# Where and how 64 table casts and the first weight and expert loads are issued in a fused encoder layer

**Profiler page.** One profiled execution on the slowest core, in us unless ns is written; L12 is line 12 of the kernel. 1 busy time (PEld: TensorE's weight loads), 2 busy tenths in 40 slices (PEclk: granted clock), 3 DMA queues, 4 the chain that ended last, 5 costly groups with the idle time before them and its releaser, 6 DMA issues.

```text
span 3367.8 us, 51449 instructions; the slowest of 8 cores (3325.3 to 3367.8 us)
## 1 busy us (share of the span) xinstructions
PE 2872.1 (85%) x15665; PEld 1499.4 (45%) x15665; DVE 2170.6 (64%) x6477; ACT 1299.0 (39%) x2135; POOL 97.8 (3%) x183
## 2 busy tenths in 40 slices
PE   4979995665464639999999999999999999999998
PEld 2543334443353415455544455454555445444443
DVE  4644555559696957887768888875787664333334
ACT  2759994433342422222224432223442222431114
POOL 1000000000000000000000000000000000000000
PEclk7989998787676769999999999999999999999999
DMA  8758698445998996656666566666566566555551
GB/s 141 136 89 132 94 143 127 76 126 154 173 199 185 184 260 205 202 190 230 211 208 191 183 232 198 206 214 189 191 216 206 178 196 218 167 188 194 188 188 69
DMA packets 236010, 595.61 MB, mean 177 GB/s; under 512 B 14304, under 2 KB 159200, under 8 KB 212576
## 3 DMA queue, kind: packets, MB, share of 16 engines
q1 hardware_dynamic: 208816, 423.03, 39.8%
q0 software_dynamic: 26928, 169.29, 25.7%
HBM read 569.01 MB, written 175.18 MB: 221 GB/s over the span
## 4 chain that ended last, share of the span: by engine, by line
PE 55%; DMA 14%; DVE 13%; ACT 8%; issue 6%; another core or an unknown queue 3%; SPq 1%; DVEq 0%; POOL 0%; ACTq 0%; POOLq 0%
PE p_all L887 21%; PE p_all L878 20%; ACT s_arena L938 7%; DMA s_arena<-u 7%; DVE s_arena L1151 7%; PE p_all L860 5%; PE p_all L660 3%; DMA s_arena<-x 2%; DMA s_arena<-rden 2%; DMA s_arena<-w_ukv 1%; PE p_all L909 1%; PE p_all L775 1%; DMA gmat<-s_arena 1%; DMA rden<-s_arena 1%
## 5 line engine op out<-in xcount | busy, mean ns | idle before, releaser
L938 ACT ACTIVATE s_arena<-p_all 128x512 bf16<-128x512 f32 (+9 forms) x1728 | 1084.8, 731 | 1865.9 <-PE p_all L878 1308.4
L1151 DVE TENSOR_TENSOR s_arena<-s_arena 128x1024 bf16<-128x1024 bf16 (+9 forms) x1800 | 981.5, 578 | 625.3 <-ACT s_arena L938 517.5
L878 PE MATMUL p_all<-s_arena 128*128 128x512 bf16 x4096 | 976.7, 382 | 26.1 <-DMA s_arena<-u 25.9
L887 PE MATMUL p_all<-s_arena 128*128 128x512 bf16 x4096 | 967.7, 380 | 0.0
L878 PEld LDWEIGHTS p_all<-s_arena 128*128 128x128 bf16 x4096 | 401.0, 99 | 515.6 <-issue 50.6
L887 PEld LDWEIGHTS p_all<-s_arena 128*128 128x128 bf16 x4096 | 406.0, 99 | 439.9 <-issue 2.3
L1151 DVE TENSOR_TENSOR s_arena<-s_arena,p_all 128x512 f32<-128x512 f32 x544 | 369.8, 684 | 213.8 <-PE p_all L887 211.8
L860 PE MATMUL p_all<-s_arena 128*128 128x128 bf16 x2048 | 282.7, 295 | 121.8 <-DVE s_arena L1151 106.8
L860 PEld LDWEIGHTS p_all<-s_arena 128*128 128x128 bf16 x2048 | 225.9, 117 | 187.6 <-issue 148.9
L1250 DVE RECIPROCAL s_arena<-p_all 64x512 f32<-64x512 f32 x32 | 107.4, 3356 | 112.6 <-PE p_all L723 112.6
L712 PE MATMUL p_all<-s_arena 96*128 96x512 bf16 x512 | 154.8, 384 | 1.6 <-ACT s_arena L938 1.6
(11 more groups left out here) (107 smaller groups left out, 1522.9 us busy)
## 6 DMA issues: line engine op xcount, KB each, us to landing
s_arena<-u SPq DMA_DIRECT2D x256, 512.0 KB, 5.9
s_arena<-v SPq DMA_DIRECT2D x64, 2048.0 KB, 9.3
gmat<-s_arena POOLq DMA_DIRECT2D x64, 1024.0 KB, 6.6
s_arena<-gmat SPq DMA_DIRECT2D x64, 1024.0 KB, 12.0
u<-peer_u POOLq DMA_DIRECT2D x32, 1024.0 KB, 15.8
v<-peer_v POOLq DMA_DIRECT2D x32, 1024.0 KB, 25.3
s_arena<-x SPq DMA_DIRECT2D x32, 512.0 KB, 8.8
scores<-s_arena SPq DMA_DIRECT2D x16, 1024.0 KB, 13.4
```

Of the source, the lines that this page charges most:

```text
L878: ins = h.matmul(pt, lhsT=Ub[q % 3][:, k % 2, c * 128:(c + 1) * 128], rhs=XT[:, :, c, :], start=c == 0, stop=c == 7)
L887: ins = h.matmul(pt, lhsT=Wb[gc % 2][:, c, t * 128:(t + 1) * 128], rhs=Vb[gc % 2][:, c, cg * 512:(cg + 1) * 512], start=c == 0, stop=c == 7)
L938: return h.activation(out=out, in_=in_, func=func, **kw)
L1151: return h.tensor_tensor(out=out, in0=in0, in1=in1, op=op)
```

**Timings so far.**

| | before |
|---|---|
| time, median of 3 runs | 3363.07 us (3358.37 to 3402.44) |
| the profiled execution | 3369.32 us, span 3367.8 us on core 5 |
| spans of the 8 cores | 3325.3 to 3367.8 us, granted clock 0.924 to 0.935 |
| PE / DVE / ACT / POOL busy | 2872.1 / 2170.6 / 1299.0 / 97.8 us |
| DMA | 595.61 MB, 177 GB/s; software queue 169.29 MB, 26928 packets |

**Reference program.**

```python
h = x
hn = rms_norm(h, g_mix)
c_q, c_kv, k_r, q_d, k_d, v_d = split(hn @ w_in)              # w_in 1024 x 2208
q, kv = rms_norm(c_q) @ w_uq, rms_norm(c_kv) @ w_ukv          # 384 x 768, 256 x 1024
o_mla = softmax attention over all 2048 keys, 8 heads
o_dil = softmax attention in three dilated windows, 8 heads
h = h + concat(rms_norm(o_mla), rms_norm(o_dil)) @ w_out
# experts: 8 heads, each chooses 16 of 16384 by two top-16 lists of 128 keys
q = (rms_norm(h) @ w_q).reshape(T, 8, 2, 64)
s1, s2 = q[:, :, 0] @ keys1, q[:, :, 1] @ keys2
top, eidx = top_k of all sums of the two top-16 lists
g = softmax(top)
a = gelu(einsum('td,thkd->thk', xn, u_tab[eidx]))
h = h + einsum('thk,thkd->td', g * a, v_tab[eidx])
h = h + sigmoid(rms_norm(h) @ w_gate) * (p @ w_proj)
return rms_norm(h, g_final)
```

**Modification.**

- A cast has its rows in another order, so that each row of 1024 elements is a packet of its own (`b` outermost, 4 rows apart), and has its own semaphore by chunk of v. The 64 casts are dealt 10 / 22 / 0 / 18 / 14 over projection, full attention, dilated attention, mixing and the first 14 chunks of the experts.
- `XT` and the first three u buffers are loaded in the mixing at `it == 9`, once the 32 casts of u are done, and the first v at `it == 12`, in two halves. `gffn` moves in SBUF to make room.
- In the experts the order of issue is u first; v in two halves at ticks 0 and 4, the gates at tick 2.
- `w_in`, `w_uq` and `w_ukv` come as plain f32 loads on SyncE's queue into space of their own, where GpSimd's queue cast them on the way; the multiplications by the gains on DVE now read f32 and write bf16.

```diff
+    w_in_f = at(44032, 70656, F32).rearrange("p (c n) -> p c n", n=IN_W)
+    w_uq_f = at(114688, 9216, F32).rearrange("p (c n) -> p c n", n=768)
+    w_ukv_f = at(123904, 8192, F32).rearrange("p (c n) -> p c n", n=1024)
...
-    gffn = at(192000, 4096, F32)
+    gffn = at(134144, 4096, F32)
...
+    def vcast(c):
+        return "vcastf" if c == 0 else "vcastb" if c < 9 else f"vcast{c % 4}"
...
# SyncE
-        load_xt(0)
-        load_xt(1)
+        for g, (c0, c1) in enumerate(PROJ):
+            sig(f"w_in{g}", 16).then_inc(h.dma_start(out=w_in_f[:, :, c0:c1], in_=w_in_d[:, c0:c1].rearrange("(c p) n -> p c n", p=128)), 0)
+            if g < 2:
+                load_xt(g)
+        sig("w_uq", 16).then_inc(h.dma_start(out=w_uq_f, in_=...), 0)
+        sig("w_ukv", 16).then_inc(h.dma_start(out=w_ukv_f, in_=...), 0)
...
+        def load_v(gc, half):
+            if half == 0 and gc >= 2:
+                e.wait_ge(sig("yp"), (gc - 2, 7))
+            if half == 0:
+                e.wait_ge(sig(vcast(gc % 16), 16), 17 + 32 if 1 <= gc % 16 < 9 else 32 + 2 * (gc % 16) + 1)
+            sig(f"v{gc % 2}", 16).then_inc(h.dma_start(out=Vb[gc % 2][:, 4 * half:4 * half + 4, :],
+                                                       in_=v16_v[gc % 16, :, 4 * half:4 * half + 4, :]), (gc, half))
...
# in SyncE's loop over the tiles of the mixing
+            if it == 9:
+                e.wait_ge(sig("ucast", 16), 31)
+                load_xT(0)
+                for q in range(3):
+                    load_u(q)
+            if it == 12:
+                load_v(0, 0)
+                load_v(0, 1)
...
-        e.wait_ge_n(sig("uv16", 16), 1024)
-        load_xT(0)
-        for q in range(3):
-            load_u(q)
         mixing_done(e)
         load_g(0)
         load_h(0)
...
-                if k == 0:
-                    load_v(gc)
-                    if gc % 16 < 15:
-                        load_g(gc + 1)
                 if k % 2 == 0 and gc * 4 + k // 2 >= 1 and gc * 4 + k // 2 + 2 < 64 * NB:
                     load_u(gc * 4 + k // 2 + 2)
+                if k % 4 == 0 and gc:
+                    load_v(gc, k // 4)
+                if k == 2 and gc % 16 < 15:
+                    load_g(gc + 1)
...
# GpSimd
-            h.dma_start(out=dst[rs, :], in_=src[rs, :]).then_inc(sig("uv16", 16).sem, 16)
+            done = sig("ucast", 16) if k < 32 else sig(vcast((k - 32) // 2), 16)
+            done.then_inc(h.dma_start(out=dst[rs, :].rearrange("(p b) n -> b p n", b=4), in_=src[rs, :].rearrange("(p b) n -> b p n", b=4)), k)
...
-        for i in range(4, NT):
-            load_xc(i)
-            if i % 2:
-                cast()
-        cast()
-        cast()
+        for i in range(4, NT + 4):
+            if i < NT:
+                load_xc(i)
+            for c in range((i - 4) * 5 // 8, (i - 3) * 5 // 8):
+                e.wait_ge(sig("pj"), ("pj4", i - 4))
+                cast(c)
...
-        for n in range(8, NDG, 8):
-            e.wait_ge(sig("dpv"), n)
-            cast()
...
-                for _ in range(3 if it == 5 else 2 if it < 17 else 0):
-                    cast()
+                for c in range(32 + (3 * (it - 5) + 1) // 2, 32 + (3 * (it - 4) + 1) // 2) if it < 17 else ():
+                    cast(c)
...
         for n in range(NTICKS):
+            one, two = units(n)
+            if one is not None and one[1] == 0 and one[0] < 14:
+                e.wait_ge(sig("a"), one)
+                cast(50 + one[0])
...
# TensorE, second()
-            e.wait_ge(sig(f"v{gc % 2}", 16), gc)
+            e.wait_ge(sig(f"v{gc % 2}", 16), (gc, 1))
...
# DVE
-                sig("ws").then_inc(ts_(w_in_sb[:, c, c0:c1], w_in_sb[:, c, c0:c1], gcols[:, c:c + 1], ALU.mult), ("in", g, c))
+                sig("ws").then_inc(ts_(w_in_sb[:, c, c0:c1], w_in_f[:, c, c0:c1], gcols[:, c:c + 1], ALU.mult), ("in", g, c))
```

More of the change, by code:

```diff
@@ L420, in load_xt @@
             sig(f"x{i % 2}", 16).then_inc(h.dma_start(out=xt[i % 2], in_=x_d[i * 128:(i + 1) * 128, :]), (i,))
-        load_xt(0)
-        load_xt(1)
+        for g, (c0, c1) in enumerate(PROJ):
+            sig(f"w_in{g}", 16).then_inc(h.dma_start(out=w_in_f[:, :, c0:c1], in_=w_in_d[:, c0:c1].rearrange("(c p) n -> p c n", p=128)), 0)
+            if g < 2:
+                load_xt(g)
+        sig("w_uq", 16).then_inc(h.dma_start(out=w_uq_f, in_=w_uq_d.rearrange("(c p) n -> p c n", p=128)), 0)
+        sig("w_ukv", 16).then_inc(h.dma_start(out=w_ukv_f, in_=w_ukv_d.rearrange("(c p) n -> p c n", p=128)), 0)
         e.wait_ge(sig("ones"), 0)
@@ L457, in _ @@
         e.wait_ge(sig("od"), 7)
[L459 to L480, removed]
         def load_u(q):
@@ L487, in load_u @@
             sig(f"u{q % 3}", 16).then_inc(h.dma_start(out=Ub[q % 3], in_=u16_v[gc % 16, :, 2 * k:2 * k + 2, :]), q)
-        def load_v(gc):
-            if gc >= 2:
+        def load_v(gc, half):
+            if half == 0 and gc >= 2:
                 e.wait_ge(sig("yp"), (gc - 2, 7))
-            sig(f"v{gc % 2}", 16).then_inc(h.dma_start(out=Vb[gc % 2], in_=v16_v[gc % 16]), gc)
+            if half == 0:
+                e.wait_ge(sig(vcast(gc % 16), 16), 17 + 32 if 1 <= gc % 16 < 9 else 32 + 2 * (gc % 16) + 1)
+            sig(f"v{gc % 2}", 16).then_inc(h.dma_start(out=Vb[gc % 2][:, 4 * half:4 * half + 4, :],
+                                                       in_=v16_v[gc % 16, :, 4 * half:4 * half + 4, :]), (gc, half))
         def load_g(gc):
@@ L515, in load_h, with load_x @@
                 out=Yacc[b % 2], in_=h_d[b * 512:(b + 1) * 512, :].rearrange("(i p) n -> p i n", p=128)), b)
-        e.wait_ge_n(sig("uv16", 16), 1024)
-        load_xT(0)
-        for q in range(3):
-            load_u(q)
+        def load_x(i):
+            if i >= 2:
+                e.wait_ge(sig("xnb"), (i - 2,))
+                e.wait_ge(sig(f"hst{i % 2}", 16), (i - 2,))
+            sig(f"hx{i % 2}", 16).then_inc(h.dma_start(out=hx[i % 2], in_=x_d[i * 128:(i + 1) * 128, :]), (i,))
+        sig("c_gffn", 16).then_inc(h.dma_start(out=gffn, in_=g_ffn_d.partition_broadcast(128)), 0)
+        load_x(0)
+        for it in range(NT + 2):
+            if it + 1 < NT:
+                load_x(it + 1)
+            if it == 9:
[6 more added lines that the diff above has]
+                load_v(0, 1)
+            if 2 <= it:
+                i = it - 2
+                e.wait_ge(sig("Sw"), (i, 1, 1))
+                sig(f"sst{i % 2}", 16).then_inc(h.dma_start(out=sc_d[i], in_=Sw[i % 2]), (i,))
+            if 1 <= it <= NT:
+                i = it - 1
+                e.wait_ge(sig("xnT"), (i,))
+                sig(f"xst{i % 2}", 16).then_inc(h.dma_start(out=xT_d[i], in_=xnT[i % 2].rearrange("p c t -> p (c t)")), (i,))
+            if it < NT:
+                e.wait_ge(sig("h"), (it, 1, 1))
+                sig(f"hst{it % 2}", 16).then_inc(h.dma_start(out=h_d[it * 128:(it + 1) * 128, :], in_=hx[it % 2]), (it,))
         mixing_done(e)
@@ L559, in load_xc @@
             sig(f"xc{i % 4}", 16).then_inc(h.dma_start(out=xT[i % 4], in_=xc_d[i]), (i,))
[L561 to L567, removed]
+        load_xc(0)
+        load_xc(1)
         load_xc(2)
@@ L570, in _, with cast @@
         sig("c_iota4", 16).then_inc(h.dma_start(out=iota4.rearrange("p i t -> p (i t)"), in_=iota4_d[:, :]), 0)
-        casts = iter([(dst, src, slice(k * 512, (k + 1) * 512)) for dst, src in ((u16_d, u_d), (v16_d, v_d)) for k in range(32)])
-        def cast():
-            dst, src, rs = next(casts)
-            h.dma_start(out=dst[rs, :], in_=src[rs, :]).then_inc(sig("uv16", 16).sem, 16)
-        for i in range(4, NT):
-            load_xc(i)
-            if i % 2:
-                cast()
-        cast()
-        cast()
+        def cast(k):
+            dst, src = (u16_d, u_d) if k < 32 else (v16_d, v_d)
+            rs = slice(k % 32 * 512, (k % 32 + 1) * 512)
+            done = sig("ucast", 16) if k < 32 else sig(vcast((k - 32) // 2), 16)
[6 more added lines that the diff above has]
+                cast(c)
         e.wait_ge(sig("qk"), PAIRS[0])
         sig("c_mask", 16).then_inc(h.dma_start(out=dmask, in_=mask_d[:, :]), 0)
-        for n in range(0, len(PAIRS), 12):
-            e.wait_ge(sig("pv"), PAIRS[n])
-            cast()
+        for n in range(22):
+            e.wait_ge(sig("pv"), PAIRS[12 * n])
+            cast(10 + n)
         e.wait_ge(sig("pv"), PAIRS[-1])
@@ L1190, in _ @@
             for c in range(8):
-                sig("ws").then_inc(ts_(w_in_sb[:, c, c0:c1], w_in_sb[:, c, c0:c1], gcols[:, c:c + 1], ALU.mult), ("in", g, c))
+                sig("ws").then_inc(ts_(w_in_sb[:, c, c0:c1], w_in_f[:, c, c0:c1], gcols[:, c:c + 1], ALU.mult), ("in", g, c))
         e.wait_ge(sig("w_uq", 16), 0)
         for c in range(3):
-            sig("ws").then_inc(ts_(w_uq_sb[:, c, :], w_uq_sb[:, c, :], gcols[:, 8 + c:9 + c], ALU.mult), ("uq", c))
```

(3 more changed lines are left out.)

**Outcome.** Run time went up by 1.9%.

The changed kernel took 3432.46 us (median of 5, 3421.34 to 3665.09) against 3366.33 us before (median of 5). In some executions the cores of one or both dies run at a lower clock, which makes the time some per cent longer, and these are left out of all comparisons. The changed kernel stands with 3421.34, 3424.94 and 3432.46 us, and the middle value, 3425 us, is what the other runs are held against. The ratio is 1.0187 times the time before, 95% interval 1.0165 to 1.0209, so 1.9% slower. The profiled execution took 3421.34 us, on core 1 a span of 3419.4 us, 51.6 us more than the one before.

A forecast was written before the change was run, and what follows sets the result against it. The prediction took TensorE to bound the experts and DMA several places ahead of them. Removing 137 us and adding 17 us of stalls gave a net 120 us: 3243 us, range 3180 to 3320 us.

The forecast's parts named there:

- about 12.2 us: From 860 to 1180 us, the software queue, mostly 18 casts, takes 219 us of engine time, about 12.2 us a cast.
- 17 us of new stalls: First 435 us of the experts: 14 added casts fill the DMA engines, u loads have little lead, costing 17 us.
- the 1.02 that had been counted: First 435 us of the experts: 14 casts add 0.39 of DMA share on top of 0.63, all the engines have.
- the rival: Experts: saturated DMA delays TensorE 10 us per chunk, clock falls, about 180 us lost, 3405 us; slower by over 2%: 0.06.
- 137 us won: Projection, start, dilated attention, mixing and handover: waits removed from the path, together 137 us.
- 25 and 7 had been counted: Projection: casts paced by tiles and smaller packets remove 25 of 36 us; at the start, plain loads remove 7 us.
- 20 counted: Dilated attention: freed of 9 casts, it loses 20 us of waits for small DMAs.
- 85 had been counted: Mixing with 7 casts fewer saves 50 of 126 us; handover with u and v loaded early saves 35 us.
- The prediction counted 7 us: At the start of the kernel: plain loads remove 7 us from the path.

**Why the prediction was wrong.**

**The main cause of the measured outcome: each cast was laid over a pattern whose outermost dimension has 4 steps, and so ran on about 4 of the 16 DMA engines, and the loads of the experts waited for those.** With 16 steps in place of 4 and nothing else changed the kernel took 3277 us instead of 3425 us, and TensorE's idle time on u fell from 94.6 to 11.6 us (84.5 to 100.7 us on the eight cores, then 0 to 11.6). The trace shows the spread directly: beside a running cast the software queue held 22.0% of 16 engines, with 3 or 4 packets of the cast in flight for 93% of the time; with 16 steps it held 68.6%, with more than 8 in flight for 71%. The Trainium skill states the rule in "DMA: Bandwidth & Descriptors", section "Why a DMA increments its semaphore by 16 and not by 1", under how many engines: the number is the largest up to 16 that divides the slowest dimension of both patterns. By that rule, 4 steps give 4 engines and 16 give 16; the trace fits both, with the shares and the packets in flight just given.

**How the loads waited.** With pieces four times as large and the same 4 steps the cast's queue held 26.5%, the share of all DMA stood at 2 tenths for 8 us, and the load of the gates moved one packet for each packet of the cast. The u load, next on SyncE's queue, took 13.39 us to be issued and landed 7.4 us after the cast. TensorE was still busy in that stretch and ran out of u only afterwards. No view tells the 16 engines apart, so that these packets shared the cast's 4 engines is read from the pace, not seen.

**What the 4 steps do not cover.** The small packets that came with them are gone with 16 steps as well. With pieces four times as large, 4 steps and a quarter of the small packets the kernel took 3372 us. So 95 of the 148 us stay with the 4 steps (and the last quarter of the small packets), and 53 us are shared by the other small packets and the size of the pieces; they were not separated. (The runs were made on different chips; the kernel before took 3351.66 to 3370.06 us beside the one and 3358.06 and 3362.56 us beside the other.)

**The step that failed: a cast "about 12.2 us" of engine time, whatever its form, and from it "17 us of new stalls" in the experts.** The prediction priced the 14 casts in the experts by the share that casts had taken before, 219 us for 18 of them, added 0.39 to a DMA share of 0.63, and called the new form only "smaller packets". In place of the 17 us the first block of the experts lost 112.6 us. A mean share says how much work there is and nothing of how it is spread. In the changed kernel the share from 1260 to 1500 us was 0.69, far below the 1.02 that had been counted, and yet TensorE stood: the work was on few engines. With the casts spread over 16 steps the share there was 0.91, the rate 234 GB/s, and the loss 15.8 us, so the count by shares came near once the form was right. The 12.2 us itself was read too high: the software queue of that stretch also carried 12 gate stores and 3 score loads. Where it carried casts alone (69.2% from 300 to 420 us of the kernel before, one cast for each 11 us), our estimate is 7.6 us a cast.

**Two consequences of that one step.** The first block of the experts took 650.6 us instead of 538.0. Of these 112.6 us, 84.9 are idle time on u (94.6 us instead of 9.7 in that block), and 26.0 are longer `first` and `second` matmuls (996.5 + 973.9 us busy over the whole kernel instead of 976.7 + 967.7). The granted clock fell with the stalls, to 0.90 between 1260 and 1500 us: a `first` group of 8 matmuls right behind a stall of 10.46 us took 3.57 us, those before the stall 1.89 us. Further ahead, casts landed 30 us after their issue, and GpSimd stood still for 54.8 us ahead of the last u cast, where the run with 16 steps stood for 10.4 us. The profile names no releaser for that wait; that the casts had queued up is our reading. So `w_out` was issued at 525 us, where the run with 16 steps did it at 483 us. DVE waited 44.5 us for it, and the dilated attention ended 36 us later than in that run (700.42 against 664.23 us for the start of the division that ends it). From the changed kernel, who waited for whom between 480 and 730 us (us in total, times, longest):

```profile
POOL u L592 <- issue: 54.8, 1, 54.8
DVE s_arena L1165 <- DMA s_arena<-w_out: 44.5, 1, 44.5
```

**"In each of the 14 chunks by 10 us": the rival named the place, and the total partly by luck.** The way to the other end that the prediction gave (the saturated DMA makes TensorE wait for u or v in every chunk, the clock falls, 3405 us) is near to what happened, 3425 us. There were 14 waits, of 6.8 us each in the mean. But the rival counted 180 us lost and 137 us won; measured were 112.6 lost, 43.1 won ahead of the experts and 17.9 behind the first block, and the errors cancel. Its reason, a saturated DMA, is wrong: the DMA share was 0.69 and the rate had fallen. That is why the chance given to slower, 0.06, was far too low; the reason looked avoidable, and with the rule on the outermost dimension the true one could be read from the diff.

**Right in kind: the terms of the gain, though too large in sum.** In the changed kernel itself the experts began only 43.1 us earlier, where 137 us had been counted. With the spread mended (16 steps) the profiled execution is 3277.8 us, 90.0 us under the one before: the experts begin 89.7 us earlier, the first block takes 15.8 us more, and the rest 16.1 us less. The 17 us counted as lost in the experts fit that. Of the gain, the projection and full attention gave 17 us (GpSimd's `w_out` issue at 483.3 instead of 500.4 us; 25 and 7 had been counted), the dilated attention 34 us (the division that ends it starts at 664.23 instead of 715.77 us; 20 counted), and mixing with handover 38 us, where 85 had been counted. That last term was mis-sized: the x waits went, but waits for stores took their place (43.95 us for `h_mid`, 30.23 us for a gate matrix in that run).

**Not foreseen: the later blocks are 18 us faster.** Behind the first block, where no cast runs, the changed kernel is 17.9 us faster than before and the run with 16 steps 16.1 us. The kernel before had TensorE idle on u for 16.2 us there and u waits of 13 to 20 us in its chain; the changed kernel has neither. The order of the loads (u issued first, v in halves) is the likely cause; no run put it back alone.

**The plain f32 weights brought nothing at the start.** The prediction counted 7 us. The projection's first tile had its weights later than before, not earlier: `w_ukv` landed at 56.8 us (38.45 + 18.39) instead of 55.2 us (8.91 + 46.30), since SyncE was issuing the loads one behind another from 5.6 to 38.4 us. No run put the weights back alone, so what else they changed is open.

**Form and place are not two causes but one product.** With the contiguous form put back, 3287 us with the 14 casts in the experts and 3330 us without them; with 4 steps, 3425 and 3366 us. The same move of work wins 43 us or loses 59 us. With 4 steps in the kernel before and nothing else changed the loss was about 0.5%, so whoever had timed the form by itself would have let it pass.

**What to carry to other kernels.**

Read the outermost dimension of a DMA's pattern before its size: here 4 steps put the transfer on about 4 engines, and the loads that shared these engines went at its pace. The sign in this profile is an engine that waits for a DMA while, shortly before, the DMA share is low and one queue holds a steady 20 to 30%. And time a new form of a background transfer where it will run, beside the loads it can delay; alone it may look free.

**What the runs showed of the hardware.**

- A cast of 512 rows in 4 steps of 128 rows brings 1536 packets under 512 B along, three for each row; in 4 steps with pieces of 4 rows it is 384, three for each piece ((39904 - 15328) / 64); with 16 steps or one contiguous range, none (15328 packets under 512 B in both kernels). In the changed kernel the software queue moved 1547 packets, 0.10 MB, from 1389 to 1392 us, right behind the issue of a cast at 1388.40 us, and held 42.8% of the engines. What these packets do was not tried.
- SyncE's queue can hold up SyncE itself: the issue of a 512 KB load took 0.32 us in the median and up to 24.6 us in the changed kernel, 14.4 us with 16 steps.
- The contiguous cast moves in bursts. Between 1383 and 1392 us of the run with the old form its queue held 91.2% of the engines and moved 1.05 MB. With rows as pieces and 16 steps the kernel was as fast or slightly faster (3277 and 3287 us, measured on different chips, so no difference is claimed).
- Cutting a cast into rows costs engine time even when it is spread well: in the full attention (300 to 420 us), where one cast is issued for each 11 us, the software queue held 89.1% with 16 steps, 74.6% with the contiguous form and 54.2% with pieces of 4 rows in 4 steps. The kernel with the smallest share was not the fastest.
